# Moving the small SBUF tensors ahead of the large buffers in a two-block transformer kernel

### What is the reference?

```python
def reference(...):
    x = first_block(...)      # 2 layers: hybrid mixer, cross attention, conv FFN (2816)
    return second_block(x, ...)   # 2 layers: GLA + SSD mixer, then dense SwiGLU, then experts

def swiglu(t, w_gate, w_up, w_down):
    return (jax.nn.silu(t @ w_gate) * (t @ w_up)) @ w_down

def moe_swiglu(h, router_w, w_gate, w_up, w_down):    # 8 experts, inner width 3584, top 2
    ...
    for e in range(N_EXPERTS):
        out = out + gates[:, e:e + 1] * swiglu(t, w_gate[e], w_up[e], w_down[e])
```

### What does the change do?

The 26 small tensors are allocated ahead of the rings, in another order, and a tensor `fill` of 24 floats per partition, which nothing reads or writes, follows them. By the description of the change every large buffer then begins at a multiple of 256 bytes in its partition. No instruction, wait, shape or size of another tensor differs.

```diff
+FILL = 24
...
+        peak = sb("peak", 2, 2)
+        total = sb("total", 2, 2)
+        lam = sb("lam", 8)
+        ffp = sb("ffp", 8)
+        const = sb("const", C_ALL)
+        eln = sb("eln", 24)
...
+        router_w = sb("router_w", KD, 8)
+        crowded = sb("crowded", 1, dt=mybir.dt.int32)
+        sb("fill", FILL)
+
         with ExitStack() as twin:
             ring_low = in_scope(twin, "ring_low", 6, CH, dt=F32R)
         ring_head = sb("ring_head", 6, CH)
...
         scores = sb("scores", 2, 512)
         probs = sb("probs", 2, 512)
-        const = sb("const", C_ALL)
-        ones = sb("ones", P)
-        zeros = sb("zeros", 512, dt=mybir.dt.bfloat16)
-        par = sb("par", A_ALL)
...
-        router_w = sb("router_w", KD, 8)
-        crowded = sb("crowded", 1, dt=mybir.dt.int32)
```

More of the change, by code:

```diff
@@ L165, in spread @@
             return ap.rearrange("p (o t) -> p o t", o=1).broadcast_to([P, k, ap.shape[1]])
+        peak = sb("peak", 2, 2)
[4 more added lines that the diff above has]
+        eln = sb("eln", 24)
+        cond = sb("cond", KD)
+        gain = sb("gain", KD)
+        chosen = sb("chosen", 2, 8)
+        ones = sb("ones", P)
+        zeros = sb("zeros", 512, dt=mybir.dt.bfloat16)
+        std = sb("std", TOK)
+        par = sb("par", A_ALL)
+        par2 = [par[:, l * B_ALL:(l + 1) * B_ALL] for l in range(DEPTH)]
+        mods = sb("mods", DEPTH, 48)
+        small = sb("small", 64)
+        dta, route, second = (sb(n, 2, 8) for n in ("dta", "route", "second"))
+        cumt = sb("cumt", 24)
+        flag = sb("flag", SLOTS + 10)
+        place = sb("place", 16, dt=mybir.dt.uint32)
+        picks = sb("picks", EXPERTS + 1, 4)
+        pick = sb("pick", 2, 4)
+        crowd = sb("crowd", 8)
+        router_w = sb("router_w", KD, 8)
+        crowded = sb("crowded", 1, dt=mybir.dt.int32)
+        sb("fill", FILL)
         with ExitStack() as twin:
```

### What did one profiled run look like?

The page is one execution under the profiler, slowest core; times in us unless marked ns, Lnnn a source line. Parts: engine busy times, 40 slices in busy tenths (PEclk is TensorE's granted clock), DMA queues, the critical chain, the costliest instruction groups (busy, mean ns, idle before and its releaser), DMA issues.

```text
span 2826.4 us, 42789 instructions
## 1 busy us (share of the span) xinstructions
PE 2735.9 (97%) x18410; PEld 2510.4 (89%) x18418; DVE 2110.1 (75%) x2088; ACT 1694.8 (60%) x1856; POOL 71.6 (3%) x114
## 2 busy tenths in 40 slices
PE   7999999999999999989999999999999999999998
PEld 6999989998999989989899999888888888888886
DVE  5777647876767657777567766688888989888896
ACT  4555446554555546645477753577777767676675
POOL 1000000001000000000010000000000000000000
PEclk9999999999999999999999999999999999999999
DMA  7545447745536467624588732598988989898894
GB/s 235 174 140 168 161 164 254 253 135 154 158 126 200 143 208 249 221 64 150 194 293 291 259 99 90 208 382 334 381 340 337 376 346 371 329 387 340 346 368 183
DMA packets 304404, 679.10 MB, mean 240 GB/s; under 512 B 16560, under 2 KB 238032, under 8 KB 261072
## 3 DMA queue, kind: packets, MB, share of 16 engines
q1 hardware_dynamic: 288832, 617.53, 60.8%
q0 software_dynamic: 15376, 58.75, 6.4%
HBM read 675.19 MB, written 4.69 MB: 241 GB/s over the span
## 4 chain that ended last, share of the span: by engine, by line
PE 74%; DVE 15%; ACT 7%; issue 2%; DMA 1%; SPq 0%; ACTq 0%; DVEq 0%
PE bank L571 71%; DVE w_lo L1366 4%; DVE ew_lo L1875 4%; ACT w_hi L1990 3%; DVE ring_tail L1325 1%; PE bank L1172 1%; ACT ring_tail L2059 1%; DMA ring_head<-in_w_in 1%; DVE ring_tail L1327 1%; PE bank L651 1%; DVE std L1301 1%; PE bank L611 1%; DVE gates L1379 1%; DVE ring_low L1288 0%; PE bank L690 0%
## 5 line engine op out<-in xcount | busy, mean ns | idle before, releaser
L1875 DVE TENSOR_TENSOR ew_lo<-ring_head,ew_hi 128x2048 fp32r<-128x2048 f32 x336 | 759.4, 2288 | 41.4 <-ACT ew_hi L2353 41.4
L2353 ACT CAST ew_hi<-ring_head 128x2048 fp32r<-128x2048 f32 x336 | 640.1, 1914 | 224.5 <-PE bank L571 224.4
L571 PE MATMUL bank<-xs_hi,ring_low 128*128 128x256 f32 (+1 forms) x2608 | 510.9, 283 | 0.0
L571 PEld LDWEIGHTS bank<-xs_hi,ring_low 128*128 128x128 f32 (+1 forms) x2608 | 413.4, 189 | 1.5 <-issue 0.7
L571 PE MATMUL bank<-ew_hi,xe_hi 128*128 128x512 f32 x896 | 353.5, 395 | 0.0
L571 PE MATMUL bank<-ew_hi,xe_lo 128*128 128x512 f32 x896 | 349.4, 390 | 0.0
L571 PE MATMUL bank<-ew_lo,xe_hi 128*128 128x512 f32 x896 | 348.8, 389 | 0.0
L571 PE MATMUL bank<-x_hi,w_hi 128*128 128x256 f32 x1152 | 326.3, 291 | 22.5 <-DVE w_lo L1366 14.7
L1366 DVE TENSOR_TENSOR w_lo<-ring_head,w_hi 128x2048 fp32r<-128x2048 f32 x108 | 247.5, 2292 | 130.5 <-ACT w_hi L1990 130.4
L571 PE MATMUL bank<-x_hi,w_lo 128*128 128x256 f32 x1152 | 319.0, 283 | 0.0
L571 PE MATMUL bank<-x_lo,w_hi 128*128 128x256 f32 x1152 | 318.7, 283 | 0.0
(11 more groups left out here) (425 smaller groups left out, 5483.1 us busy)
## 6 DMA issues: line engine op xcount, KB each, us to landing
ring_head<-in_moe_w_gate SPq DMA_DIRECT2D x112, 1024.0 KB, 7.3
ring_head<-in_moe_w_up SPq DMA_DIRECT2D x112, 1024.0 KB, 7.1
ring_head<-in_moe_w_down SPq DMA_DIRECT2D x112, 1024.0 KB, 7.1
ring_head<-in_w_in SPq DMA_DIRECT2D x82, 1024.0 KB, 5.4
ring_tail<-in_ada_w POOLq DMA_DIRECT2D x48, 1024.0 KB, 7.4
ring_head<-in_ffn_w_in SPq DMA_DIRECT2D x44, 1024.0 KB, 6.1
ring_head<-in_ffn_w_out SPq DMA_DIRECT2D x22, 1024.0 KB, 8.2
ring_head<-in_xa_kv SPq DMA_DIRECT2D x16, 1024.0 KB, 5.4
```

Source lines behind the costliest of these rows:

```text
L571: ins = nc.tensor.matmul(out, lhsT, rhs, start=start, stop=stop, **kw)
L1875: v.tensor_tensor(ew_lo[:, h, :], ring(c % 6), ew_hi[:, h, :].bitcast(F32), ALU.subtract).then_inc(w_used[c % 6], 1)
L2353: a.copy(ew_hi[:, (e * len(PARTS) + c) % DEPTH_HI, :], ring(c % 6)).then_inc(f.count(part_hi), 1)
```

### How fast was the old version?

| | |
|---|---|
| median of 3 runs | 2829.64 us (2827.49, 2829.64, 2831.5) |
| span of the profiled execution | 2826.4 us |
| TensorE busy | 2735.9 us (97%), 18410 matmuls |
| VectorE, ScalarE busy | 2110.1 us (75%), 1694.8 us (60%) |
| DMA | 679.10 MB, mean 240 GB/s |
| 2100 to 2400 us (experts) | TensorE busy 299.48 of 300 us, DMA share 0.92, 360 GB/s |
| 900 to 1200 us (first stack) | TensorE busy 291.52 of 300 us, DMA share 0.61, 204 GB/s |
| chain that ended last | TensorE 74%, VectorE 15%, ScalarE 7%, DMA 1% |
| mean granted TensorE clock | 0.987 of full speed |

### What was expected?

The prediction took TensorE to bound the kernel (74% of the span by the chain of waits). Its sum was 2829.6 less 1 to 2 us, 2828 us, most likely no change; range 2800 to 2835 us.

### Did it help?

The kernel needs nearly the same time, 0.47% more.

The changed kernel takes 2842.24 us (median of 4 runs, 2840.64 to 2846.68) against 2828.56 us (4 runs, 2827.36 to 2831.5): 1.0047 times as long, 95% interval 1.0033 to 1.0062. It is slower by about 14 us, outside the predicted range.

What follows compares the result with a forecast made beforehand.

Steps and rivals of the forecast that it cites:

- Only the speed of a single instruction or transfer can move, through the start addresses of its operands: Whole kernel: instructions and order stay the same, so only operands' start addresses could change a single instruction's or transfer's speed.
- The step that failed: TensorE matmuls: the constant 13 ns beyond the columns, same at both widths, was taken for a fixed fp32r price.
- The rival put beside it: TensorE: 13 ns is the price of starts off 256 bytes; removal brings up to 208 us; chance about one in six.
- The slower case that was named: Buffers sharing one remainder collide, VectorE's 2.29 us subtractions grow some 5%, dense layers wait: about 2838 us; slower 0.11.
- VectorE and ScalarE: VectorE's 2048-wide subtraction takes 2287 and 2292 ns at different remainders, so no address dependence; the same expected of ScalarE.
- The transfers: Faster transfers pay only where an engine waits: a few per cent of 20.6 and 20.0 us waits, about 1 us.

### Why was the prediction wrong?

**The main cause.** The forecast was 2828 us, most likely no change; the kernel took 2842.2 us. TensorE is busy for 1725 of the first 1800 us, and there, outside the dense layers, about three of four products with weights take one operand from the group of the rings and the other from the buffers laid out behind it. Before, the two groups lay 32 bytes apart modulo 256; the change put both on a multiple of 256, and the 256-column matmul of such a pair went from 116.7 to 120.0 ns from start to start. With the small tensors left in their new place and 32 unused bytes put between the two groups, the kernel took 2826.3 us instead of 2842.2, and the step was 116.7 ns again. With the original order and only the second group moved by 96 bytes, it took 2837.4 us against 2828.7. So it is the distance between the two groups and not the place of the small tensors. That the second group's own start on 256 bytes costs the time is excluded by the steps: at remainder 160 an activation took 116.7 ns against weights at 128 and 120 ns against weights at 160.

**"Only the speed of a single instruction or transfer can move, through the start addresses of its operands"** named the right way in, and that TensorE is what could matter was right. But a matmul's step does not hang on its own operands alone: products of the activations `xs` with `chunk_high`, weights that lie in the same group as `xs` and so at the same remainder before and after, went from a median of 118 to 120 ns among the ring's products. How the neighbours enter is open.

**The step that failed** is the one that took the 13 ns which each matmul carries beyond its columns for a fixed price of the fp32r matmul, because it is the same at 256 and at 512 columns. Both stretches behind that reading, the dense layer and the experts, have both operands at the same remainder. Products across the two groups stood in the same trace at 116.7 ns, 10 ns beyond the 107 ns that the prediction gave the columns: the price already depended on addresses. The rival put beside it, that a start off 256 bytes costs something, pointed the wrong way: dense matmuls with both starts at remainder 160 and with both at 0 took 120 ns alike. What was missed is that two addresses act together.

**The slower case that was named**, buffers that share one remainder and then collide, had the right condition and the wrong engine: VectorE's subtraction for the dense layers took 2292 ns before and after, where the case wanted 5% more. It is TensorE's two operands that showed the loss. The time named for this case, 2838 us, came near the measured one by luck. A slower end was given a chance of 0.11.

**VectorE and ScalarE** did not move, as forecast (busy 2110.1 and 2110.7 us, 1694.8 and 1696.7 us).

**The transfers** did become cheaper and no gain from it shows: the hardware queue's packets took 60.8% of a 2826.4 us span before (1718 us) and 59.8% of 2838.8 us after (1698 us), while the chain of waits holds 1% of DMA in both. The Trainium skill, DMA: Bandwidth & Descriptors, section "How a descriptor splits into AXI transactions", says that a transaction must start on 256 bytes, so that a descriptor which does not start there begins with bytes that are fetched, unused, and still cost beats on the bus. For a descriptor of whole 256-byte blocks that makes one transaction more, which is how the prediction put it. The page words it for reads, and here it is the destination that moved; the direction agrees, with 1.2% less packet time.

**Size.** 17.8 us of longer steps became 12.4 us of span: steps over 320 ns, which hold TensorE's waits, fell by 9.3 us in total, and all other steps added 3.9 us.

### What carries over to other kernels?

When buffers move in SBUF, look at the distance between a matmul's streamed operand and its weights modulo 256, not at each one's alignment: in 256-column fp32r products 32 or 64 bytes of distance gave 113 to 118 ns a matmul, operands at the same remainder gave 120. In time that was 16 us of 2842, given back by 32 unused bytes. Read the start-to-start step of stretches without waits pair by pair, and change one pair at a time: for 512 columns 32 bytes made it worse (227 to 233 ns), and where 256-column products gained, longer waits of TensorE took most of the gain back. Aligning for cheaper transfers pays only where an engine waits for them.

### What did the runs show of the hardware that was not expected?

With a granted clock of 1.00 (2.4 GHz), the step of back-to-back 256-column fp32r matmuls depends on the distance between the streamed operand and the weights: 120.0 ns at the same remainder, 118.9 ns at 128 bytes, 116.7 ns at 32, 113.3 ns in the stretch measured at 64. Over all steps with the ring's weights, 32 and 64 bytes are alike (629.1 and 630.3 us in total). The distance acts either way round: with the ring streamed and `xs` as weights the median step also went from 118 to 120 ns when both came to the same remainder. With 512 columns the order turns: 227 ns at the same remainder, 233 ns with the weights 32 bytes further on. Why is open.

The Trainium skill, SBUF — State Buffer, section "Who interferes with whom", gives TensorE two independent read ports, one for the streamed operand and one for weights. These steps do not fit two ports that are independent in every respect, since the two addresses together set the pace (116.7 or 120.0 ns); whether it is a conflict of memory banks or something in the hand-over of weights was only argued, and no run here shows it.

Packets into buffers that start on a multiple of 256 bytes took less time, though not those of every size. On the hardware queue the packets of 1 KB took 51.0 and 50.9 ns in the two kernels with the rings at remainder 128, and 49.2 to 49.4 ns in the four with the rings at 0; those of 8 KB did not become shorter (336.3 ns before, 337.8 ns after). For the queue that fills `ring_tail` the share of the span was 6.0, 6.0 and 5.9% in the three kernels that have it on 256 bytes, 6.4, 6.3 and 6.3% in those with remainders of 160, 32 and 64.
